# Mixer of a hybrid conv/pool step: order of the first group's matmuls, spread of a weight fold, and four PSUM banks for the output projection

### What is the reference?

```python
def layer_step(x, conv_hist, pool_hist, p0, ...):
    x = x + 0.5 * swiglu(rmsnorm(x, norm_ffn1), ffn1_gate, ffn1_up, ffn1_down)   # 1024 -> 2816 -> 1024
    h = rmsnorm(x, norm_mix)
    proj = h @ w_in                       # (B,T,2048) = [B | C | u | p], 512 columns each
    conv_out, new_conv = short_conv(gc * u, conv_hist, conv_w)      # causal, 3 taps
    y_conv = gb * conv_out
    # 4 groups of 128 channels: trailing mean over 2/4/8/16 positions minus the token,
    # then a 128x128 map pool_w[g] and a scale per channel
    y_pool, new_pool = multi_scale_pool(p, pool_hist, p0, pool_w, pool_scale)
    x = x + jnp.concatenate([y_conv, y_pool], axis=-1) @ w_out
    x = x + 0.5 * swiglu(rmsnorm(x, norm_ffn2), ffn2_gate, ffn2_up, ffn2_down)
    return rmsnorm(x, norm_final), new_conv, new_pool
```

### Which lines change?

In the first group the pool matmuls are called behind three convolution blocks instead of one. The scaling of the pool map is a function of its own, called in the first group; the four parts of the fold are called one by one around the second group's blocks instead of all ahead of them. For the second group, the first group's output projection is called behind three convolution blocks instead of two, with the finish of the pool ahead of it. Each output projection takes banks 5, 6, 4 and 7 for its four sums instead of alternating 5 and 6.

```diff
-    ob_cnt = [0]
...
-    def fold_pool():
-        slot = mix_slots["o1"]
+    def fold_scale():
         for gi in range(4):
             P.op("act", lambda e, gi=gi: e.activation(out=poolb[:, gi, :], in_=poolw[:, gi, :], func=AF.Copy,
                                                       scale=cw[:, 12 + gi:13 + gi]),
                  reads=[("poolw",), ("cw",)], writes=[("poolb", gi)], c=act_c(128) + 90)
-        for gi in range(4):
-            for dh in range(2):
-                P.op("pe", lambda e, gi=gi, dh=dh: e.matmul(
...
-            for dh in range(2):
-                P.op("act", lambda e, gi=gi, dh=dh: e.activation(
...
+
+    def fold_pool(gi):
+        slot = mix_slots["o1"]
+        for dh in range(2):
+            P.op("pe", lambda e, dh=dh: e.matmul(
+                ps[5 + dh][:, 0:512], lhsT=poolb[:, gi, :], rhs=ring_dn(slot)[:, gi, dh * 512:(dh + 1) * 512],
+                start=True, stop=True),
+                reads=[("poolb", gi), ("ring", slot, gi)], writes=[("ps", 5 + dh)], c=216)
+        for dh in range(2):
+            P.op("act", lambda e, dh=dh: e.activation(
+                out=ring_dn(slot)[:, gi, dh * 512:(dh + 1) * 512], in_=ps[5 + dh][:, 0:512], func=AF.Copy),
+                reads=[("ps", 5 + dh)], writes=[("ring", slot, gi)], c=act_c(512))
 
     def mix_wout(g):
...
-                ob = 5 + ob_cnt[0] % 2
-                ob_cnt[0] += 1
+                ob = (5, 6, 4, 7)[2 * ti + dh]
...
     for gi_, g in enumerate(MIX_ORDER):
...
-        if gi_ == 1:
-            fold_pool()
+        if gi_ == 0:
+            fold_scale()
+            for i in range(3):
+                mix_conv(g, i)
+            mix_pool_win(g)
+            mix_conv(g, 3)
+            mix_pool_fin(g)
+            continue
         if final:
             mix_pool_win(g)
...
+        if gi_ == 1:
+            fold_pool(0)
         mix_conv(g, 0)
+        if gi_ == 1:
+            fold_pool(1)
         if not final:
             mix_pool_win(g)
+        if gi_ == 1:
+            fold_pool(2)
         mix_conv(g, 1)
-        if gi_:
-            mix_wout(before)
-            for tt in mix_geom(before)["tiles"]:
-                norm(tt, 0)
-        mix_pool_fin(g)
-        mix_conv(g, 2)
+        if gi_ == 1:
+            fold_pool(3)
+            mix_pool_fin(g)
+            mix_conv(g, 2)
+        mix_wout(before)
+        for tt in mix_geom(before)["tiles"]:
+            norm(tt, 0)
+        if gi_ != 1:
+            mix_pool_fin(g)
+            mix_conv(g, 2)
         mix_conv(g, 3)
```

More of the change, by code:

```diff
@@ L788, in fold_pool @@
                  reads=[("poolw",), ("cw",)], writes=[("poolb", gi)], c=act_c(128) + 90)
-        for gi in range(4):
-            for dh in range(2):
-                P.op("pe", lambda e, gi=gi, dh=dh: e.matmul(
-                    ps[5 + dh][:, 0:512], lhsT=poolb[:, gi, :], rhs=ring_dn(slot)[:, gi, dh * 512:(dh + 1) * 512],
-                    start=True, stop=True),
-                    reads=[("poolb", gi), ("ring", slot, gi)], writes=[("ps", 5 + dh)], c=216)
-            for dh in range(2):
-                P.op("act", lambda e, gi=gi, dh=dh: e.activation(
-                    out=ring_dn(slot)[:, gi, dh * 512:(dh + 1) * 512], in_=ps[5 + dh][:, 0:512], func=AF.Copy),
-                    reads=[("ps", 5 + dh)], writes=[("ring", slot, gi)], c=act_c(512))
+    def fold_pool(gi):
[9 more added lines that the diff above has]
+                reads=[("ps", 5 + dh)], writes=[("ring", slot, gi)], c=act_c(512))
     def mix_wout(g):
```

### What does the profiler show before the change?

The page is one execution under the profiler, slowest core; times in us unless marked ns, Lnnn a source line. Parts: engine busy times, 40 slices in busy tenths (PEclk is TensorE's granted clock), DMA queues, the critical chain, the costliest instruction groups (busy, mean ns, idle before and its releaser), DMA issues.

```text
span 1193.6 us, 19748 instructions; the slowest of 8 cores (1189.2 to 1193.6 us)
## 1 busy us (share of the span) xinstructions
PE 1172.7 (98%) x6836; PEld 627.0 (53%) x6836; DVE 601.9 (50%) x944; ACT 271.4 (23%) x631; POOL 166.2 (14%) x283
## 2 busy tenths in 40 slices
PE   7899999999999999999999999999999999999997
PEld 7544454454454454476776754445445445445455
DVE  3753343443453345777876746344344334334476
ACT  4611111111101112345544421111111111111233
POOL 4400000000000001335543510000000000000012
PEclk9999999999999999999999999999999999999999
DMA  9879006006004008381320527601501402400123
GB/s 207 236 124 180 7 1 106 1 1 106 1 13 68 1 5 128 63 124 36 51 50 19 115 39 111 102 1 17 91 1 26 81 1 36 72 1 1 46 114 142
DMA packets 71281, 75.31 MB, mean 63 GB/s; under 512 B 45584, under 2 KB 45584, under 8 KB 71184
## 3 DMA queue, kind: packets, MB, share of 16 engines
q0 software_dynamic: 21024, 41.95, 22.4%
q1 hardware_dynamic: 50016, 31.84, 10.3%
q10 hardware_dynamic: 144, 0.26, 0.1%
HBM read 94.15 MB, written 10.03 MB: 87 GB/s over the span
## 4 chain that ended last, share of the span: by engine, by line
PE 93%; DMA 2%; DVE 2%; issue 1%; POOL 1%; ACT 1%; SPq 0%; POOLq 0%; DVEq 0%; ACTq 0%
PE ps L529 54%; PE ps L560 27%; PE ps L634 6%; PE ps L812 4%; PE ps L657 2%; DMA xres<-xp 1%; DMA ring<-w_in 1%; DVE hp L416 0%; POOL wsum L694 0%; POOL scr L699 0%; ACT junk L403 0%; PE ps L440 0%; DVE xres L819 0%; DVE tbuf L772 0%; PE ps L857 0%
## 5 line engine op out<-in xcount | busy, mean ns | idle before, releaser
L529 PE MATMUL ps<-hT,ring 128*128 128x512 bf16 (+2 forms) x3680 | 683.9, 340 | 1.3 <-ACT junk L403 1.2
L529 PEld LDWEIGHTS ps<-hT,ring 128*128 128x128 bf16 x3680 | 334.5, 98 | 332.4 <-issue 5.1
L540 DVE TENSOR_TENSOR scr<-scr,ps 128x512 bf16<-128x512 f32 (+2 forms) x230 | 134.8, 587 | 454.9 <-PE ps L529 449.2
L560 PE MATMUL ps<-ring,scr 128*128 128x512 bf16 x1488 | 354.3, 379 | 1.1 <-DVE xres L567 1.1
L567 DVE SCALAR_TENSOR_TENSOR xres<-ps,xres 128x512 f32<-128x512 f32 x406 | 275.1, 689 | 52.5 <-PE ps L560 45.9
L538 ACT ACTIVATE scr<-ps 128x512 f32<-128x512 f32 (+2 forms) x230 | 118.5, 516 | 757.3 <-PE ps L529 755.4
L560 PEld LDWEIGHTS ps<-ring,scr 128*128 128x128 bf16 x1488 | 143.6, 98 | 164.2 <-issue 2.1
L634 PE MATMUL ps<-hT,ring 128*128 128x256 bf16 (+1 forms) x864 | 94.5, 268 | 0.0
L403 ACT ACTIVATE junk<-xres 128x1024 bf16<-128x1024 f32 x67 | 70.6, 1054 | 77.1 <-DVE xres L567 40.5
L634 PEld LDWEIGHTS ps<-hT,ring 128*128 128x128 bf16 x864 | 81.3, 98 | 12.1 <-issue 0.3
L352 POOL DMA_DIRECT2D ring<-ffn_gate x14 | 10.2, 726 | 506.7 <-PE ps L529 386.9
(11 more groups left out here) (69 smaller groups left out, 307.8 us busy)
## 6 DMA issues: line engine op xcount, KB each, us to landing
ring<-ffn_gate POOLq DMA_DIRECT2D x9, 1024.0 KB, 11.4
ring<-ffn_up POOLq DMA_DIRECT2D x9, 1024.0 KB, 16.2
ring<-ffn_down POOLq DMA_DIRECT2D x9, 1024.0 KB, 10.6
yp<-xres SPq DMA_DIRECT2D x16, 512.0 KB, 2.6
xres<-xp SPq DMA_DIRECT2D x14, 512.0 KB, 10.8
ring<-w_in POOLq DMA_DIRECT2D x4, 1024.0 KB, 12.6
ring<-w_out POOLq DMA_DIRECT2D x2, 1024.0 KB, 18.4
gbc<-norm_ffn SPq DMA_DIRECT2D x2, 512.0 KB, 10.9
```

The lines of the kernel that those rows point to most:

```text
L529: ins = e.matmul(ps[bank][:, 0:N], lhsT=ring_gu(slot[0])[:, slot[1] + jj, kc, :], rhs=hT[:, kc, tok0:tok0 + N], start=(kc == 0), stop=(kc ...
L540: P.op("dve", lambda e: e.tensor_tensor(out=aT[:, buf, jj, off:off + N], in0=sg[:, sk, 0:N], in1=ps[ub][:, 0:N], op=ALU.mult), reads=[("sg ...
L560: ins = e.matmul(ps[db][:, 0:512], lhsT=aT[:, buf, jj, ti * 128:(ti + 1) * 128], rhs=ring_dn(ds)[:, do + jj, dh * 512:(dh + 1) * 512], sta ...
```

### How long did it take before?

| | |
|---|---|
| time, median of 3 | 1193.9 us (1193.02 to 1195.04) |
| profiled execution, its own time | 1195.26 us |
| profiled execution, span of the slowest core | 1193.6 us |
| spans of the 8 cores | 1189.2 to 1193.6 us |
| TensorE matmul busy | 1172.7 us (98%) |
| VectorE / ScalarE / GpSimd busy | 601.9 (50%) / 271.4 (23%) / 166.2 us (14%) |
| chain that ended last, TensorE share | 93% |
| convolution matmuls (L634) | 94.5 us, 864 instructions |
| output projection matmuls (L812) | 62.2 us, 272 instructions |
| pool matmuls (L657) | 31.9 us, 288 instructions |

### What happened to the run time?

Run time stayed within half a per cent, down by 0.23%.

The changed kernel takes 1190.9 us (median of nine runs) against 1193.35 us (nine runs of the kernel before): the ratio is 0.9977, with a 95% interval of 0.9968 to 0.9986, so it is faster by 0.14 to 0.32%, about 2.7 us.

A forecast was written before the change was run, and what follows sets the result against it. TensorE was taken to bound the mixer, busy 211.95 of 215 us; 1.16 us for the banks and 0.6 us for the fold made 1.8 us, from 1193.9 to 1192.1 us, between 1190.0 and 1194.6 us.

The forecast's parts named there:

- the term for the banks: Output projections: with four banks, third and fourth sums no longer wait for VectorE to empty the first two; 1.16 us gained.
- The term for the fold: Fold: parts called apart let other matmuls lie between ScalarE's copy and its bank's next use; 0.6 us of 1.04 gained.
- The term for the load: First pool matmuls: the 0.56 us wait for the w_in load stays, since a later call changes little.
- The way to the other side: Projections sharing banks 4 and 7 with pool matmuls wait for copies, 0.52 us in eight groups: 1196.3 us; slower had 0.13.

### Why was the prediction right in direction and short in size?

The forecast was 1192.1 us, a gain of 1.8 us, in a range of 1190.0 to 1194.6 us. The measured time is 1190.9 us, a ratio of 0.9977 (0.9968 to 0.9986), so the gain is about 2.7 us, half as much again as forecast. The largest chance, 0.58, had gone to a change within 0.2%; the result is 0.23%, just beyond, with an interval that reaches to both sides of 0.2%. That the sum came as near as it did is in part luck: 0.6 us for the fold, which did not come, made up for a part of what the term for the banks lacked. With all the idle time that it named gone, the forecast had put the kernel at 1191.1 us; the measured time lies just below that, though the waits for the load and in the fold are still there.

**The main cause is the two further PSUM banks of the output projection.** With the four sums of a projection on banks 5, 6, 4 and 7 and every call where it was before, the kernel took 0.9975 (0.9965 to 0.9985) of the time of before; with all the new call order and the sums still on banks 5 and 6, it took 0.9996 (0.9986 to 1.0006). Both kernels have a plain DMA in place of the transposing one and are compared with the kernel before as it is; that replacement alone left the time at 0.9999 (0.9989 to 1.0008). TensorE bounds the mixer (busy 211.95 of 215 us before), and with two banks the third and fourth sum of a projection had to wait until VectorE had added the first and second into the residual. VectorE's adds stood in its queue behind pool and convolution work, some of it waiting for GpSimd; an add then ended 0.2 to 0.7 us too late, by the starts of the sums. With four banks the adds come just as late and nobody waits for them. With the new order on two banks the second add of the fifth projection began 630.16 - 625.49 = 4.67 us after the projection; in the changed kernel it is 628.45 - 623.77 = 4.68 us, out of the same sequence:

```profile
626.39 0.68 DVE L818 TENSOR_TENSOR xres<-ps,xres 128x512 f32<-128x512 f32 x1
626.99 0.41 DVE L775 TENSOR_TENSOR scr<-tbuf,Bsb 128x256 bf16<-128x256 f32 x1
628.10 0.42 DVE L714 SCALAR_TENSOR_TENSOR scr<-wsum,pext 128x256 bf16<-128x256 f32 x1 [0.71 <-POOL wsum L693]
628.45 1.47 DVE L818 TENSOR_TENSOR xres<-ps,xres 128x512 f32<-128x512 f32 x2
```

Those are rows of VectorE's timeline (start us, us, instruction, idle before): L818 is the add, L714 a pool operation. The second add still starts behind L714 and its wait of 0.71 us for GpSimd.

**The term for the banks was right in kind and mis-sized: 1.16 us forecast, 2.9 us measured.** The step that failed in size: the forecast added up the idle times that the timeline shows in front of projection matmuls (0.52, 0.30 and twice 0.17 us), and held that the rows name nearly all of the idle time. They do not. A 512-column matmul has a record of 379 ns, whose end the profile models, but in a run the next one starts 216 ns later, so the end of a record lies 0.16 us behind the moment at which the next matmul could have started. A wait below 0.16 us shows no idle time, and a longer one shows 0.16 us too little. Starts of rows do not have this fault. From the start of a projection to the start of the work behind it, undisturbed core 4 of the two profiles has:

| projection (the second has one 0.87 us block between its sums) | before, us | after, us | less |
|---|---|---|---|
| second | 558.82 to 567.74: 8.92 | 559.38 to 567.16: 7.78 | 1.14 |
| third | 581.71 to 588.99: 7.28 | 581.46 to 588.37: 6.91 | 0.37 |
| fourth | 602.96 to 610.11: 7.15 | 602.34 to 609.25: 6.91 | 0.24 |
| fifth | 624.08 to 631.56: 7.48 | 623.22 to 630.13: 6.91 | 0.57 |
| sixth | 645.53 to 653.03: 7.50 | 644.10 to 651.01: 6.91 | 0.59 |

The sum is 2.91 us. The third and fourth projection showed no idle time at all before, and gave 0.61 us. A new hole takes some of it back: after the second projection 48 convolution matmuls and what follows them take 5.57 us to the next block where 5.24 us are usual, 0.33 us (0.17 us shown, with no releaser named). That leaves 2.58 us, against the 2.57 us by which that core's time from the first projection to feed-forward 2's first down-projection fell.

The trace's semaphore records tell what the hole is. The sum behind it has three waits: for ScalarE's copy out of a convolution bank, and for the DMAs of two normalised tiles, which had landed before 497 us. The copy on core 4, in the changed kernel and in the one before:

```profile
572.01 0.36 ACT L765 ACTIVATE scr<-ps 128x256 f32<-128x256 f32 x1
...
571.46 0.36 ACT L766 ACTIVATE scr<-ps 128x256 f32<-128x256 f32 x1
```

It stands behind norm operations of 1.06 us each. In the changed kernel TensorE comes to that sum 0.58 us sooner, at 572.40 us, just as the copy ends (572.37 us); its queue then passes the three waits one after another, at 572.41, 572.52 and 572.62 us, and the sum starts at 572.73 us. Before, the copy ended at 571.82 us, the three waits were passed between 571.86 and 572.12 us while earlier matmuls ran, and the sum started without a hole at 572.98 us. No run was made to test this reading.

The Trainium skill, "Perfetto Trace Analysis", section "Identifying the Most-Contended Engine", warns that the busy share of matmuls is a poor measure of how near TensorE is to its limit, because matmuls are pipelined, and points to MFU (the matmul arithmetic done against the peak) and the busy share of the weight loads instead. This trace agrees with the warning: TensorE is 98% busy in both profiles. The busy share of the weight loads does not show the change either, it is 53% in both. The Trainium skill, "Perfetto Trace Analysis", section "Optimization Strategy", says that a gap that comes back again and again on the engine that should be saturated can mean too little SBUF or PSUM for the next tile. That is what was found here, with 0.2 to 1.1 us in each of five projections.

**The term for the fold was wrong: 0.6 us forecast, nothing measured.** The step that failed is that calling the fold's four parts apart would put other matmuls between a copy and the next use of its bank. The program's list scheduler picks by modelled ready time first, and the order of the calls decides only among operations that are ready together. The streams of TensorE, GpSimd and the DMA queues came out in the same order, row for row, as before the change; only VectorE's and ScalarE's differ, in a few neighbouring rows. TensorE waited 1.08 us for ScalarE's copy in the fold, where it had waited 1.04 us; over all cores of the profiles of either order the wait lies between 1.02 and 1.10 us.

**The term for the load was right.** Calling the first pool matmuls behind three convolution blocks was judged to change little, since TensorE already did more than three blocks before the weights landed; the wait was 0.56 us before and 0.70 us after, and the blocks ahead of it are the same 80 matmuls. That difference need not be the order's: the wait differs from core to core, from none to 0.87 us on the eight cores of the profile before and from none to 1.34 us on those of the profile after.

**The way to the other side did not come about.** It was that sharing banks 4 and 7 with the pool matmuls would make projections or pool matmuls wait for those banks, up to 1196.3 us. No pool or projection matmul of the mixer shows a wait for a bank in the changed kernel, and its later projections take 6.91 us each, 32 matmuls at the unhindered 216 ns.

**The clock moved in the profiles and not in the comparison.** On cores 0 to 3 of the profile before, 48 convolution matmuls took 6.30 us where they take 5.24 us at full clock, and 24 feed-forward matmuls took 6.30 us instead of 5.18 us; with two smaller pieces that is 2.7 us on the slowest core. It comes on top of the change's gain in the profiled spans, which differ by 4.5 us. With the kernel before run with plain DMAs, the granted clock was 1.00 there on all eight cores, and the time from the first projection to feed-forward 2's first down-projection was still 164.95 us, where the changed kernel with plain DMAs took 162.07 us at the same clock.

### What carries over to other kernels?

Where TensorE is saturated and another engine empties its banks in order among other work, give consecutive sums enough banks that a late add does no harm. One bank more than the alternating pair was enough in the trace here, since the adds were late by less than one sum of 1.73 us. Size such waits from the starts of rows against the unhindered spacing, not from the idle time shown: that understated this one by a factor of 2.5. Before pricing a new call order, look whether the order of the calls is what orders the engine; a scheduler that goes by ready time may leave the stream as it was.

### What did the runs show of the hardware?

A plain DMA of a 256 KB tile in place of the transposing one changed the kernel's time by nothing that can be measured (0.9999, 0.9989 to 1.0008), where the tiles are written well ahead of their readers (two tiles read at 573 us had landed before 497 us). Three semaphore waits in front of one matmul were passed by TensorE's queue one after another, 0.11 us apart, though two of the three semaphores had been raised 76 us before; that costs nothing while earlier matmuls run, and is part of the hole of 0.33 us where TensorE had none left. The granted clock fell on one die for about 16 us in one profiled execution, to 0.81 between 684 and 698 us, between its two levels of 1.2 and 2.4 GHz, though TensorE of the profiled core had shown no idle time since 651.7 us; it did not in the same kernel with plain DMAs. What set it off stays open.
